# One weight tensor, laid out by partition first, for a decoder layer on eight cores

**Trace summary.** The page is one execution under the profiler, slowest core; times in us unless marked ns, Lnnn a source line. Parts: engine busy times, 40 slices in busy tenths (PEclk is TensorE's granted clock), DMA queues, the critical chain, the costliest instruction groups (busy, mean ns, idle before and its releaser), DMA issues.

```text
span 500.7 us, 4205 instructions; the slowest of 8 cores (494.6 to 500.7 us)
## 1 busy us (share of the span) xinstructions
PE 407.6 (81%) x1640; PEld 263.4 (53%) x1640; DVE 335.9 (67%) x322; ACT 189.9 (38%) x192; POOL 0.2 (0%) x4
## 2 busy tenths in 40 slices
PE   4888875696769559885989899997799989999960
PEld 4733322232223224664767678865577666776630
DVE  0446256444626651795888898878767988887997
ACT  2500000000000003652676654545776565765610
POOL 0000000000000000000000000000000000000000
PEclk9978988888979788999799999999999989999995
DMA  8999999999999999999999999999999999999922
GB/s 218 302 321 340 342 337 336 332 340 330 332 349 333 339 336 338 337 334 334 334 341 330 349 328 338 342 323 340 339 334 344 333 339 336 339 330 342 335 89 84
DMA packets 23347, 160.21 MB, mean 320 GB/s; under 512 B 2848, under 2 KB 2976, under 8 KB 4384
## 3 DMA queue, kind: packets, MB, share of 16 engines
q1 hardware_dynamic: 22464, 157.42, 93.0%
q10 hardware_dynamic: 864, 2.53, 2.0%
HBM read 158.89 MB, written 1.05 MB: 319 GB/s over the span
## 4 chain that ended last, share of the span: by engine, by line
DMA 55%; PE 17%; DVE 16%; ACT 7%; issue 4%; ACTq 1%; SPq 0%; DVEq 0%
DMA raw<-w_in 30%; DMA raw<-w_mod 9%; DMA raw<-w_out 8%; DMA raw<-w_up 8%; DVE lo L496 6%; PE ps L769 5%; ACT hi L336 4%; DVE raw L473 4%; PE ps L781 3%; PE ps L723 3%; PE ps L718 1%; PE ps L719 1%; DVE arena L546 1%; ACT arena L394 1%; PE ps L731 1%
## 5 line engine op out<-in xcount | busy, mean ns | idle before, releaser
L496 DVE TENSOR_TENSOR lo<-raw,hi 128x2048 fp32r<-128x2048 f32 x75 | 171.4, 2289 | 57.4 <-ACT hi L336 56.6
L336 ACT CAST hi<-raw 128x2048 fp32r<-128x2048 f32 x75 | 143.0, 1908 | 108.4 <-DMA raw<-w_in 71.0
L473 DVE CUSTOM_DVE_ANT_0 raw<-raw,c,columns_sb 128x2048 f32<-128x2048 f32 x47 | 110.3, 2347 | 90.7 <-DMA raw<-w_mod 84.3
L769 PE MATMUL ps<-raw,x_in 128*128 128x512 f32 x128 | 81.2, 792 | 44.0 <-DMA raw<-w_in 33.9
L718 PE MATMUL ps<-hi,u_own 128*128 128x512 f32 x236 | 96.4, 408 | 13.9 <-ACT hi L336 13.7
L719 PE MATMUL ps<-hi,u_own 128*128 128x512 f32 x236 | 93.2, 395 | 0.0
L769 PEld LDWEIGHTS ps<-raw,x_in 128*128 128x128 f32 x128 | 30.9, 253 | 87.9 <-DMA raw<-w_in 51.6
L723 PE MATMUL ps<-lo,u_own 128*128 128x512 f32 x236 | 67.3, 407 | 6.7 <-DVE lo L496 6.5
L718 PEld LDWEIGHTS ps<-hi,u_own 128*128 128x128 f32 x236 | 44.8, 190 | 29.1 <-ACT hi L336 12.7
L723 PEld LDWEIGHTS ps<-lo,u_own 128*128 128x128 f32 x236 | 42.4, 190 | 25.9 <-DVE lo L496 18.3
L357 ACT CAST u_own<-x_in 128x128 fp32r<-128x128 f32 x16 | 4.8, 297 | 132.6 <-DVE x_in L513 132.6
(11 more groups left out here) (98 smaller groups left out, 237.6 us busy)
## 6 DMA issues: line engine op xcount, KB each, us to landing
raw<-w_in SPq DMA_DIRECT2D x68, 1024.0 KB, 19.0
raw<-w_mod SPq DMA_DIRECT2D x47, 1024.0 KB, 20.4
raw<-w_up SPq DMA_DIRECT2D x16, 1024.0 KB, 19.6
raw<-w_out SPq DMA_DIRECT2D x16, 1024.0 KB, 19.8
x_in<-xt ACTq DMA_DIRECT2D x4, 512.0 KB, 10.6
arena<-w_grp SPq DMA_DIRECT2D x1, 1024.0 KB, 18.0
raw<-w_mod SPq DMA_DIRECT2D x2, 512.0 KB, 16.1
out<-z SPq DMA_DIRECT2D x4, 256.0 KB, 2.8
```

What stands on the lines that cost most here:

```text
L336: nc.scalar.copy(hi[:, m % HI], raw[:, slot(("w", m))]).then_inc(w_hi, 1)
L473: nc.vector.tensor_tensor_reduce(out=tile, in0=tile, in1=c2[:], scale=0.5, scalar=bias[:, n:n + 1], op0=ALU.mult, op1=ALU.add, accum_out=m ...
L496: nc.vector.tensor_tensor(lo[:, s], raw[:, s], hi[:, m % HI].bitcast(F32), ALU.subtract).then_inc(w_lo, 1)
L769: nc.tensor.matmul(ps[:, bank], u_full[:, k, T:], raw[:, s, n * NB:(n + 1) * NB], start=k == 0, stop=k == NK - 1)
```

**Old kernel.**

| what | before |
|---|---|
| time, median of 3 runs | 503.0 us (502.0 to 504.51) |
| the profiled execution: its own time | 502.51 us |
| its span on the slowest core | 500.7 us (cores: 494.6 to 500.7) |
| TensorE busy | 407.6 us (81%) |
| VectorE busy | 335.9 us (67%) |
| ScalarE busy | 189.9 us (38%) |
| DMA packets and bytes | 23347, 160.21 MB |
| mean rate over the span | 320 GB/s |
| chain that ended last: DMA | 55% |

**Reference program.**

```python
def _layer(x, c, w_ada, b_ada, w_in, w_pool_grp, pool_scale, sinks, w_pool_up, w_attn_up, w_out, ln_g, ln_b):
    mod = jax.nn.silu(c) @ w_ada + b_ada                       # w_ada: 2048 x 6144
    shift, scale, gate = jnp.split(mod, 3, axis=-1)
    u = x * (1 + scale[:, None, :]) + shift[:, None, :]
    h = u @ w_in                                               # w_in: 2048 x 8704
    p_in, p_gate, q, k, v, a_gate, g_merge = jnp.split(
        h, [OFF_PGATE, OFF_Q, OFF_K, OFF_V, OFF_AGATE, OFF_MERGE], axis=-1)
    y_pool = _pool_mixer(p_in, w_pool_grp, pool_scale) * jax.nn.silu(p_gate)
    y_attn = _sliding_window_attention(q, k, v, sinks) * jax.nn.silu(a_gate)
    g_pool, g_attn = jnp.split(jax.nn.sigmoid(g_merge), N_BRANCHES, axis=-1)
    merged = g_pool * (y_pool @ w_pool_up) + g_attn * (y_attn @ w_attn_up)
    out = merged @ w_out
    return _layernorm(DEEPNORM_ALPHA * x + gate[:, None, :] * out, ln_g, ln_b)
```

**Patch.** The host now packs every tile into one tensor of shape 128 x 148 x 2048, indexed by partition, then by place in the stream. A tile is a slice of it at one place: 128 pieces of 8 KB, one from each partition's row. The last tile is still read in two halves of 1,024 columns.

```diff
-            def source(tile):
-                if tile[0] == "mod":
-                    return w_mod[tile[1]]
-                stage, chunk, quarter = WEIGHTS[tile[1]]
-                if stage == "first":
-                    return w_in1[quarter]
-                return {"in": w_in2, "up": w_up, "out": w_out}[stage][chunk, quarter]
-
...
                 if tile == ("mod", 3 * NK - 1):
                     for i in range(LAST_PARTS):
-                        sp.dma_start(raw[:, n % RAW, part_cols(i)], source(tile)[:, part_cols(i)]
+                        sp.dma_start(raw[:, n % RAW, part_cols(i)], w_stream[:, n, part_cols(i)]
                                      ).then_inc(part_landed[i], 16)
                 else:
-                    sp.dma_start(raw[:, n % RAW], source(tile)).then_inc(landed[n % RAW], 16)
+                    sp.dma_start(raw[:, n % RAW], w_stream[:, n]).then_inc(landed[n % RAW], 16)
...
+    by_stage = {"first": lambda c, q: w_in1[q], "in": lambda c, q: w_in2[c, q], "up": lambda c, q: w_up[c, q],
+                "out": lambda c, q: w_o[c, q]}
+    w_stream = flat(np.stack([w_mod[n] if kind == "mod" else by_stage[WEIGHTS[n][0]](*WEIGHTS[n][1:])
+                              for kind, n in STREAM], axis=1))
...
-    shared = {"cols": cols, "identity": np.eye(P, dtype=np.float32), "sinks": flat(sinks), "w_mod": w_mod,
-              "w_in1": w_in1, "w_in2": w_in2, "w_grp": w_g, "w_up": w_up, "w_out": w_o}
+    shared = {"cols": cols, "identity": np.eye(P, dtype=np.float32), "sinks": flat(sinks),
+              "w_stream": w_stream, "w_grp": w_g}
```

More of the change, by code:

```diff
@@ L109, with hybrid_layer @@
 AT_Z = (68, 70)
-def hybrid_layer(nc, xt, cols_in, identity, consts, sinks, w_mod, w_in1, w_in2, w_grp, w_up,
-                 w_out, out):
+def hybrid_layer(nc, xt, cols_in, identity, consts, sinks, w_stream, w_grp, out):
     with ExitStack() as ctx:
@@ L1018 @@
     tensors = {name: nc.dram_tensor(name, a.shape, F32, kind="ExternalInput").ap() for name, a in per_core[0].items()}
-    names = ("xt", "cols", "identity", "consts", "sinks", "w_mod", "w_in1", "w_in2", "w_grp", "w_up", "w_out")
+    names = ("xt", "cols", "identity", "consts", "sinks", "w_stream", "w_grp")
     out = nc.dram_tensor("out", [T, D], F32, kind="ExternalOutput").ap()
```

**Forecast.** The prediction took the kernel as bound by its weight stream: 148 tiles x 3.12 us = 462 us, plus an unchanged start and tail, so no change was likeliest, at 503.0 us, range 494 to 522.

**Outcome.** New time over old: 0.9956, so close to no change.

The kernel with the change takes 500.74 us (median of 10 runs, 499.94 to 502.07), the kernel before 503.0 us (10 runs, 501.53 to 504.51). The ratio is 0.9956 with a 95% interval of 0.9942 to 0.997: 2.3 us faster, which is 0.44% and clear of the noise. The profiled execution took 500.1 us.

The account below looks back on a forecast made before the run.

Parts of the forecast that it names:

- Bound by the stream: Weight stream, 60 to 400 us: DMA share 1.00, 336 to 338 GB/s a core; no instruction or packet added or taken.
- So the sum depends only on the rate: Whole stream: 148 tiles x 3.12 us = 462 us, start and tail unchanged; one per cent of rate is 4.6 us.
- Nothing that the new order could recover: Weight stream: rates of 336, 338, 336, 336 GB/s leave nothing to gain; no change likeliest, 503 us, chance 0.45 within 0.5%.
- the four stretches: Parts of the run from 60 to 400 us, reading different tensors at 336, 338, 336, 336 GB/s.
- fewer collisions between the cores: Weight reads from HBM: could give 1 to 2%, 495 us; chance 0.22 of faster by over 0.5%.
- The slower end: Weight reads: pieces 1.21 MB apart collide in memory banks; 5% less rate, 24 us more, 527 us; chance 0.33 slower by over 0.5%.

Follow-up runs that it names:

- two variants of it: The change with places in each row shuffled, 496.58 us, and with 12 unused places ending each row, 496.05 us; kernel before 495.98 us.
- unpadded ones: Against the kernel before, one tensor in stream order with each tile 1 MB in one piece: 496.61 us against 495.98, ratio 1.0021.
- shuffled places: The change with places in a partition's row shuffled (55 n mod 148): 496.58 us against 495.98 for the kernel before, ratio 1.0015.

**Why the prediction of no change was wrong.**

**The cause of the measured gain.** The change makes the last of the 16 DMA engines lag less. Every tile is complete only when all 16 engines have brought their part. In the kernel before, the gap between the first and the last engine grew from 2.4 us early to 7.6 us late, with the change from 2.5 to 4.3 us. In the last half tile the last engine was 4.12 us behind the mean of the 16 before and 2.25 us with the change, and the latest increment of any core came at 484.75 and now at 482.80 us, 1.95 us earlier, where the time fell by 2.3 us; the engines' mean landing moved the other way, from 478.00 to 479.10 us. The tile that the slowest core waits for last was 7.7 us behind its mean before (a tile of w_out, landed at 474.83 us) and is 2.0 us behind it now (a tile of w_ada, 479.69 us). The clock of TensorE is not the cause: cores 4 to 7 had a granted clock of 0.88 to 0.89 in the execution before and 0.93 in the one after, but on cores 0 to 3, at 0.93 in both, the lag fell just so, from 4.46 to 2.34 us. Five traces of partition-first layouts on four occasions all show a small lag (1.80, 1.87, 1.95, 1.99 and 2.25 us), three of unpadded 1 MB tiles a larger one (3.08, 3.60 and 4.12 us). The Trainium skill, in "DMA: Bandwidth & Descriptors", section "Why a DMA increments its semaphore by 16 and not by 1", says that the engines of one DMA finish independently and that only the full 16 means that all has landed. The trace agrees: on core 3 of the kernel before, the 16 increments of the last half tile were spread over 8.7 us.

**Bound by the stream: right.** The forecast said that only the addresses change and that packets, bytes and the work after the last tile stay. The weights' queue moves 22464 packets and 157.42 MB in both, and 15.67 us before and 15.60 us after lie between the last increment and the end.

**"So the sum depends only on the rate": the step that failed.** The sum took the stream as 148 tiles at 3.12 us, a mean rate, and had no term for the engine that comes last. The rate moved as forecast, hardly at all (336 GB/s in both), and yet the time fell, because the stream ends with its slowest engine: the term that was missing went from 4.12 to 2.25 us. That 500.74 us lies so near to the forecast 503 and inside its range of 494 to 522 is luck: less lag and less rate nearly cancel, and neither stood in the sum. The lag was in the trace of before, 4.1 us on average and up to 6.2 us, but not in the rows of the issues, which give only the median from issue to landing (19.0 and 20.4 us, which the forecast read as 18 to 20).

**"Nothing that the new order could recover": wrong for the same reason.** The forecast took equal rates in the four stretches as a sign that nothing was to be gained. A busy share of 1.00 over 16 engines until 400 us says that each of them works, not that they are equally far. The one faster way that it named, fewer collisions between the cores and so more rate, did not happen.

**The slower end: right in kind, wrong in size.** It was said that pieces far apart might cost rate, with 5% less and 527 us as the price. There is such a loss, but it is 1.1 us in the first pair of traces (335.9 for 336.3 GB/s), 2.0 us for the change on another chip and 2.3 to 2.4 us for two variants of it on a third (338 for 340 GB/s), with the DMA share at 0.99 for 1.00. Whether collisions in the memory make it is not shown. With rows 1.25 MiB apart, a rounder distance, the time was 496.05 us against 495.98 us for the kernel before, no worse. The Trainium skill, in "DMA: Bandwidth & Descriptors", section "Latency and other measured facts", reports copies with rows 512 KiB apart at 207 GB/s and 2 MiB apart at 164 GB/s for each direction. No run here used those distances; at 1.16 and 1.25 MiB these loads kept 336 to 339 GB/s.

**The gain is small because two terms oppose, and it does not travel.** In the two pairs of traces the change gives 1.9 and 1.2 us of lag and takes 1.1 and 2.0 us of rate. At the first measurement the lag won: ratio 0.9956. On two chips after it, where the kernel before takes 495.6 and 494.8 us, the same change had ratios of 1.0018 [1.0003, 1.0034] and 1.0011 [0.9989, 1.0034]. On the one with a trace of both kernels, the lost rate was the larger term, 2.0 us against 1.2 us of lag. No second measurement of the gain exists.

**What stays open.** Why an engine falls behind with 1 MB tiles is not settled. That each engine reads the same 64 KB of every 1 MB was my theory. Tiles padded by 72 KB, which ends that, were 1.7 us faster than unpadded ones (494.92 and 496.61 us), with a lag of 2.21 in place of 3.60 us, but their late gap was 5.5 us against 5.9 us, so the theory doesn't hold for the gap. Why rows far apart leave the engines idle for some 0.7% more is open as well. So is why the first measurement had 336 GB/s with either layout where the others had 338 to 341: a packet of 8 KB took 386 to 388 ns there and 382 to 384 ns on the others, which says where the time went and not why. Two things that set the sign of the whole, the smaller cost of rate and the larger lag at the first measurement, thus rest on one execution of each kernel.

**What to carry to other kernels.**

When a kernel is bound by a stream that all 16 DMA engines share, look at the spread of each DMA's 16 increments and not only at busy share and GB/s; a tile lands with the slowest engine, and the time is that of the slowest core. A layout by partition first narrowed that spread and cost 0.1 to 0.6% of rate; 1 MB tiles in one piece with a small unused stretch after each kept the rate and were as fast as the kernel before or faster (ratios 0.9988 and 0.9964). A difference of half a per cent in such a kernel should be measured on more than one chip before it is believed.

**What the runs showed of the hardware that was not expected.**

- The same kernel before took 503.0 us at the first measurement and 496.0, 495.6 and 494.8 us on three chips after it, with 336 GB/s and, on the one of them with a trace, 340 GB/s a core in mid-stream. That difference is three times that of the change.
- The 16 engines drift apart during the kernel: in the kernel before from 2.4 to 7.6 us between the first and the last increment of a tile, at a DMA share of 1.00 from 60 to 440 us.
- With rows 1.16 or 1.25 MiB apart, the packets did not get longer (383.4 and 383.0 ns for 8 KB with 1 MB tiles and with shuffled places on one chip; 387.9 and 386.0 ns before and after at the first measurement), yet the rate fell: the time went into gaps between packets (DMA share 0.99 for 1.00).
